# Eight expert bodies written out in a row instead of a loop over pairs of experts

## The chip, the cores and the metric

The kernel runs on one core of one Trainium2 chip. The metric is the device time of one execution in microseconds, lower being better. Before the change it is 2193.56 us, the median of three runs (2193.51 to 2196.91).

## The reference, cut to what matters

The program is a two-layer hybrid backbone over 256 latent tokens and 256 context tokens of width 1024, all in fp32. The second layer ends in a mixture of experts: each token is sent to two of eight experts, and each expert is a SwiGLU with an inner width of 3584. The part that matters here, in words of the reference's sizes:

```
D_MODEL = 1024
N_EXPERTS = 8
TOP_K = 2
FF_EXPERT = 3584
# per expert e, for the tokens routed to it:
#   h = silu(x @ w1[e]) * (x @ w3[e])      (1024 -> 3584)
#   y = h @ w2[e]                          (3584 -> 1024)
# out token = sum over its two experts of gate * y
```

The three weight matrices of one expert are 1024 x 3584 twice and 3584 x 1024 once in fp32, 14.7 MB each, so 352 MB are read for the eight experts.

## The kernel before, in words

Everything ahead of the experts (conditioning, both attentions, DeltaNet, the dense SwiGLU, the SSD, the router) is straight code and is not touched. `experts(0)` then handles up to 128 tokens of every expert; `experts(1)` stands behind a run-time test, `nc.If(full > P)`, for the case in which an expert got more than 128 tokens. In the profiled execution the test is false and only its branch is run.

Inside `experts(r)` each engine has its own program, and they meet only at semaphores:

- An expert is cut into `NB` = 7 chunks of 512 inner columns. Per chunk six transfers of 1 MB bring weights: `load(sp, kind, e, c)` issues two of them for each of the three kinds (w1, w3, w2) on SyncE's queue. They land in the six slots `RAW[0..5]`; a slot is loaded again as soon as TensorE has used it (`s_used[kind]`).
- ScalarE rounds each landed half to a high part (`high`, line 132), VectorE subtracts it to get the low part (`low`, line 136). Every product is then three fp32r matmuls (high-high, high-low, low-high).
- TensorE does per chunk `up` for w1 (24 matmuls, lines 2708 to 2710), `turn` (4 transposes of the gated product of the chunk before, line 2718), `up` for w3 (24 matmuls), in chunks 4 and 5 `gather` (4 transposes of the next expert's tokens each, line 2450), and `down` for w2 of the chunk before (24 matmuls, lines 2739 to 2741). That is 540 matmuls and transposes per expert.
- ScalarE also does the silu (2797), the high part of the turned product (2778), and once an expert `copy_y` (2784). VectorE also does the gating product (2847) and the low part of the turned product (2832), for which `down` waits.
- GpSimd fetches the next tokens (2437) and stores an expert's result (2823), half a MB each. Its eight experts are written out already; it has no loop.

The order of the experts on TensorE, ScalarE, VectorE and SyncE is set by `over_experts`. Experts 0 and 7 are written out, because the first and the last differ in their waits. Experts 1 to 6 are three turns of a hardware loop (`eng.Fori`) with two bodies in it. One such loop runs on each of the four engines, so each engine has two taken branches back to the loop's start, between experts 2 and 3 and between experts 4 and 5, and falls out of the loop after expert 6. Inside the loop an expert's number is a pair `(p, 1)` or `(p, 2)` of a loop register and an offset. Semaphore values and weight addresses that depend on it are computed by register instructions as the loop runs (`at`, `at_expert`); outside of it they are constants.

Of the kernel before, what the change touches and what calls it, by code (L numbers as in the profile page):

```python
# [33 lines left out]
E, FE = 8, 3584  # L34
# [15 lines left out]
def build(nc, t, out):  # L50
    with ExitStack() as ctx:
# [14 lines left out]
        def rounded(v):  # L66

            width, parts = twins[v.tensor.name]
            for a, b, twin in parts:
                if a <= v.offset < b:  # L70
                    return bass.AP(tensor=twin, offset=v.offset - a, ap=[[b - a, v.ap[0][1]]] + [list(x) for x in v.ap][1:])
# [36 lines left out]
        def cut(at, *shape):  # L108
            n = 1
            for s in shape:  # L110
                n *= s
            v = ar[:, at:at + n]
            if len(shape) == 1:
                return v
            names = "abcd"[:len(shape)]
            return v.rearrange(f"p ({' '.join(names)}) -> p {' '.join(names)}", **dict(zip(names, shape)))
# [2226 lines left out]
        NB = FE // 512  # L2343
# [3 lines left out]
        def half_view(v, kind):  # L2347
            return v.rearrange("p (k f) -> p k f", k=4) if kind < 2 else v.rearrange("p (j n) -> p j n", j=2)
# [12 lines left out]

        def at(e, times, add):

            return times * e + add if isinstance(e, int) else 2 * times * e[0] + (times * e[1] + add)

        def parity(e):
            return (e if isinstance(e, int) else e[1]) % 2

        def at_expert(v, e):
            return v[:, bass.ds(at(e, 1, 0), 1)] if not isinstance(e, int) else v[:, e:e + 1]  # L2370

        def over_experts(eng, body):

            body(0)
            with eng.Fori(0, E // 2 - 1) as p:
                body((p, 1))
                body((p, 2))
            body(E - 1)

        def is_first(e):  # L2380
            return isinstance(e, int) and e == 0

        def is_last(e):
            return isinstance(e, int) and e == E - 1

        def turns_before(e, add=0):
            return 2 + add if is_first(e) else at(e, 9, add + 1)

        def turn_bank(e, i):
            return 4 + (i if is_first(e) else parity(e) + 1 + i) % 2

        def gathers(c, last):

            return [c - 4] if c in (4, 5) and not last else []

        def slot(kind, e, n, h):

            return h if kind == 2 and is_last(e) and n == NB - 1 else 2 * kind + h  # L2400

        def experts(r):
# [8 lines left out]
            def load(sp, kind, e, c):  # L2411

                src = at_expert((w1e, w3e, w2e)[kind], e).rearrange("p a k f -> p (a k) f")
                for h in range(2):
                    part = src[:, 4 * h:4 * h + 4, c * 512:c * 512 + 512] if kind < 2 else src[:, 4 * c + 2 * h:4 * c + 2 * h + 2, :]
                    s = slot(kind, e, c, h)
                    if s != 2 * kind + h:
                        sp.wait_ge(s_used[0], 2 * NB * E - 1 + h)
                    elif not (isinstance(e, int) and NB * e + c == 0):
                        sp.wait_ge(s_used[kind], at(e, 2 * NB, 2 * c + h - 1))  # L2420
                    sp.dma_start(half_view(RAW[s], kind), part).then_inc(s_w[s], 16)

            def high_weights(act, kind, e, n):
                for h in range(2):
                    s = slot(kind, e, n, h)
                    act.wait_ge(s_w[s], at(e, 16 * NB, 16 * (n + 1)) if s == 2 * kind + h else 16 * NB * E + 16)
                    high(act, HIGH[s], RAW[s]).then_inc(s_hi[kind], 1)
# [25 lines left out]
            def gathered_high(act, e, i, g, q, modulated):  # L2453
                act.wait_ge(s_ms, turns_before(e, i + 1))
                for k in range(4):
                    kk = 4 * g + k
                    ins = act.activation(xl[q][:, kk, :], quad(turn_bank(e, i))[:, k, :], ACT.Identity,
                                         bias=shift1[:, kk:kk + 1], scale=scale1[:, kk:kk + 1])
                ins.then_inc(s_vx, 1)
                act.wait_ge(s_vx, modulated + 1)  # L2460
                act.activation(rounded(xh[q][:, 4 * g:4 * g + 4, :]), xl[q][:, 4 * g:4 * g + 4, :], ACT.Copy).then_inc(s_mh, 1)
# [8 lines left out]
            if r == 0:  # L2470
# [9 lines left out]
                def front_sp(sp):  # L2480
                    ssd_sp(sp)
                    sp.wait_ge(s_yd, 8)
                    sp.dma_start(wr, t["moe_router"].rearrange("(k p) e -> p k e", p=P)).then_inc(s_wr, 16)
                    load(sp, 0, 0, 0)
                    sp.wait_ge(s_y, 4)
                    load(sp, 1, 0, 0)
                    load(sp, 2, 0, 0)
# [190 lines left out]
            with nc.Block() as block:  # L2678
                @block.sync
                def _(sp):  # L2680
                    front_sp(sp)

                    def body(e):
                        first = is_first(e)
                        for c in range(1 if first else 0, NB):
                            load(sp, 0, e, c)
                            load(sp, 1, e, c)
                            if c:
                                if not (first and c == 1):
                                    load(sp, 2, e, c - 1)  # L2690
                            else:
                                load(sp, 2, e - 1 if isinstance(e, int) else (e[0], e[1] - 1), NB - 1)
                    over_experts(sp, body)
                    load(sp, 2, E - 1, NB - 1)

                @block.tensor
                def _(pe):
# [46 lines left out]
                    def body(e):  # L2744
# [3 lines left out]
                        for c in range(NB):  # L2748
# [16 lines left out]
                            if lagged:  # L2765
                                down(e, i_turn, c - 1)
                    front_pe(pe)
                    over_experts(pe, body)
                    turn(E - 1, NB, NB - 1)
                    down(E - 1, NB, NB - 1)  # L2770

                @block.scalar
                def _(act):
                    def turned_high(e, i, n):
                        act.wait_ge(s_ms, turns_before(e, i + 1))
                        if not (isinstance(e, int) and NB * e + n < 2):
                            act.wait_ge(s_used[2], at(e, 2 * NB, 2 * n - 2))
                        act.activation(rounded(prodTh[:, (parity(e) + n) % 2, :]), bank[turn_bank(e, i)][:, :], ACT.Copy).then_inc(s_mh, 1)

                    def copy_y(e):  # L2780
                        act.wait_ge(s_used[2], at(e, 2 * NB, 0))
                        act.wait_ge(s_yfree, at(e, 1, 0))
                        for half in range(2):
                            ins = act.activation(ysb[:, half * 512:half * 512 + 512], bank[6 + half][:, :], ACT.Copy)
                        ins.then_inc(s_yc, 1)

                    def body(e):
                        first, last = is_first(e), is_last(e)
                        i = 0
                        for c in range(NB):  # L2790
                            if not (first and c == 0):
                                turned_high(e, i, c - 1)
                                i += 1
                            act.wait_ge(s_used[0], at(e, 2 * NB, 2 * c + 2))
                            if not (first and c < 2):
                                act.wait_ge(s_pr, at(e, NB, c - 1))
                            act.activation(silu_h[:, (parity(e) + c) % 2, :], bank[(parity(e) + c) % 2][:, :], ACT.Silu).then_inc(s_sl, 1)
                            if not (last and c == NB - 1):
                                high_weights(act, 0, e, c + 1)
                                high_weights(act, 1, e, c + 1)  # L2800
                            if c == 0 and not first:
                                copy_y(e)
                            for g in gathers(c, last):
                                gathered_high(act, e, i, g, 1 - parity(e), at(e, 2, 2 + g))
                                i += 1
                            high_weights(act, 2, e, c)
                    front_act(act)
                    over_experts(act, body)
                    turned_high(E - 1, NB, NB - 1)
                    copy_y(E)  # L2810

# [183 lines left out]
```

## Time and profile before

| | before |
|---|---|
| median of 3 runs | 2193.56 us (2193.51 to 2196.91) |
| span of the profiled execution | 2196.3 us |
| TensorE matmul busy | 2040.0 us (93%), 10598 instructions |
| VectorE busy | 1394.3 us (63%) |
| ScalarE busy | 1164.8 us (53%) |
| bytes moved | 507.12 MB |
| mean granted TensorE clock | 0.967 |
| experts' part of the span | about 1190 to 2166 us |

The span runs from the first to the last instruction of the one profiled execution; no separate time is listed for that execution, and its span is 2.7 us above the median. Busy time counts matmuls, activations and the like; register, branch and semaphore instructions are not in it. "Idle before" is the time in which an engine had nothing running ahead of an instruction, with what released it; "issue" means that nothing the profile shows released it. A granted clock of 1.00 stands for 2.4 GHz.

### The profile page before, as it was taken

Reading aid. Unit: us, or ns where it says so; the run is one execution under the profiler, and the core shown is the slowest. Engines: PE = TensorE matmul, PEld = TensorE weight load, DVE = VectorE, ACT = ScalarE, POOL = GpSimd, SP = SyncE. Lnnn points to the kernel's source line nnn. Section 1 sums busy time; section 2 is a strip of 40 time slices with the busy share of each in tenths; the row PEclk is TensorE's granted clock in tenths of the full one; section 3 lists DMA queues with packets and bytes.
Section 4 is the critical chain, followed back from the end, with each engine's and each line's share of the span. In section 5 each row is a group of like instructions: output and inputs, shape, how many; then the busy total and the mean of one; then the engine's idle time right before and its main releaser. Section 6 shows DMA issues by size and latency. Waiting matters only on the chain. (4 is left out here: it accounts for less than half of the span.)

```text
span 2196.3 us, 26857 instructions
## 1 busy us (share of the span) xinstructions
PE 2040.0 (93%) x10598; PEld 1664.0 (76%) x10598; DVE 1394.3 (63%) x1327; ACT 1164.8 (53%) x1349; POOL 204.6 (9%) x225
## 2 busy tenths in 40 slices
PE   3999998999999999989897999999999999999994
PEld 1667657998888888878576788888788878888783
DVE  3562276336522232468664888888888888888884
ACT  3221255544422222353544777777677777777673
POOL 0001014511100000008111000000000000000001
PEclk8999989999999999999897999999999999999997
DMA  8667410012374423230115999999999999999993
GB/s 299 243 233 292 167 59 18 1 44 92 118 253 147 115 77 115 77 117 20 61 56 215 350 373 372 378 382 375 349 368 379 375 355 374 377 379 368 372 350 142
DMA packets 246502, 507.12 MB, mean 231 GB/s; under 512 B 12126, under 2 KB 80919, under 8 KB 239975
## 3 DMA queue, kind: packets, MB, share of 16 engines
q1 hardware_dynamic: 242919, 491.17, 62.1%
q0 software_dynamic: 3456, 14.16, 1.7%
q8 instruction: 92, 1.51, 0.3%
q14 instruction: 35, 0.29, 0.0%
HBM read 485.34 MB, written 19.96 MB: 230 GB/s over the span
## 5 line engine op out<-in xcount | busy, mean ns | idle before, releaser
L136 DVE TENSOR_TENSOR arena_r<-arena,arena_r 128x2048 fp32r<-128x2048 f32 (+1 forms) x432 | 916.7, 2134 | 353.3 <-ACT arena_r L132 352.6
L132 ACT ACTIVATE arena_r<-arena 128x2048 fp32r<-128x2048 f32 (+1 forms) x432 | 768.1, 1791 | 331.7 <-DMA arena<-in_moe_w 243.1
L2710 PE MATMUL bank<-arena_r,gate_rows_r 128*128 128x512 f32 x896 | 350.5, 391 | 0.0
L141 PE MATMUL bank<-hT_r,arena_r 128*128 128x512 f32 (+3 forms) x696 | 266.0, 382 | 15.2 <-DVE arena_r L136 12.6
L2708 PE MATMUL bank<-arena_r,arena_r 128*128 128x512 f32 x672 | 267.6, 398 | 1.3 <-DVE arena_r L136 1.3
L142 PE MATMUL bank<-catT_r,arena_r 128*128 128x512 f32 (+3 forms) x696 | 263.7, 379 | 0.0
L143 PE MATMUL bank<-hT_r,arena_r 128*128 128x512 f32 (+3 forms) x696 | 263.6, 379 | 0.0
L2709 PE MATMUL bank<-arena_r,arena_r 128*128 128x512 f32 x672 | 261.9, 390 | 0.0
L2710 PEld LDWEIGHTS bank<-arena_r,gate_rows_r 128*128 128x128 f32 x896 | 168.6, 188 | 36.0
L2739 PE MATMUL bank<-arena_r,hT_r 128*128 128x512 f32 x448 | 178.5, 399 | 14.0 <-DVE catT_r L2832 13.4
L2741 PE MATMUL bank<-arena_r,catT_r 128*128 128x512 f32 x448 | 175.6, 392 | 0.0
L2740 PE MATMUL bank<-arena_r,hT_r 128*128 128x512 f32 x448 | 175.4, 391 | 0.0
L141 PEld LDWEIGHTS bank<-hT_r,arena_r 128*128 128x128 f32 (+2 forms) x696 | 131.6, 189 | 49.2 <-DVE arena_r L136 13.1
L143 PEld LDWEIGHTS bank<-hT_r,arena_r 128*128 128x128 f32 (+2 forms) x696 | 131.4, 189 | 25.9
L142 PEld LDWEIGHTS bank<-catT_r,arena_r 128*128 128x128 f32 (+2 forms) x696 | 131.5, 189 | 24.9
L2708 PEld LDWEIGHTS bank<-arena_r,arena_r 128*128 128x128 f32 x672 | 126.4, 188 | 26.7 <-DVE arena_r L136 2.5
L2709 PEld LDWEIGHTS bank<-arena_r,arena_r 128*128 128x128 f32 x672 | 126.5, 188 | 24.6
L2739 PEld LDWEIGHTS bank<-arena_r,hT_r 128*128 128x128 f32 x448 | 84.6, 189 | 37.7 <-DVE catT_r L2832 19.8
L1939 ACT ACTIVATE arena<-bank 128x512 f32<-128x512 f32 x22 | 13.2, 598 | 165.6 <-PE bank L143 165.6
L2708 PE MATMUL bank<-arena_r 128*128 128x512 f32 x224 | 88.4, 395 | 11.0 <-issue 4.8
L2741 PEld LDWEIGHTS bank<-arena_r,catT_r 128*128 128x128 f32 x448 | 84.5, 189 | 18.0
L2740 PEld LDWEIGHTS bank<-arena_r,hT_r 128*128 128x128 f32 x448 | 84.6, 189 | 16.7
(417 smaller groups left out, 2845.7 us busy)
## 6 DMA issues: line engine op xcount, KB each, us to landing
arena<-in_moe_w SPq DMA_DIRECT2D x336, 1024.0 KB, 5.9
gate_rows<-in_ada_w SPq DMA_DIRECT2D x40, 1024.0 KB, 7.6
arena<-in_ffn_w SPq DMA_DIRECT2D x44, 512.0 KB, 5.1
arena<-in_ev_w_in SPq DMA_DIRECT2D x14, 1024.0 KB, 5.5
arena<-in_ffn_w SPq DMA_DIRECT2D x11, 1024.0 KB, 4.9
arena<-in_od_w_in SPq DMA_DIRECT2D x9, 1024.0 KB, 5.4
arena<-in_ada_w SPq DMA_DIRECT2D x8, 1024.0 KB, 17.6
expert_rows_in<-ada_bias_rows SPq DMA_DIRECT2D x8, 1024.0 KB, 7.4
```

Source lines behind the costliest of these rows:

```text
L132: return act.activation(rounded(hi), v, ACT.Copy)
L136: return dve.tensor_tensor(rounded(v), v, rounded(hi).bitcast(F32), ALU.subtract)
L141: pe.matmul(acc, xh_, wh_, start=start, stop=False)
L142: pe.matmul(acc, xh_, wl_, start=False, stop=False)
L143: return pe.matmul(acc, xl_, wh_, start=False, stop=stop)
L1939: act.activation(sl[:, n % 2, :], bank[n % 2][:, :], ACT.Silu).then_inc(s_sl, 1)
L2708: pe.matmul(out_bank, hi, wh[:, k, :], start=(kk == 0), stop=False)
L2709: pe.matmul(out_bank, hi, wl[:, k, :], start=False, stop=False)
L2710: mm = pe.matmul(out_bank, lo, wh[:, k, :], start=False, stop=(kk == KD - 1))
L2739: pe.matmul(bank[6 + half][:, :], hi, wh[:, j, o], start=st, stop=False)
L2740: pe.matmul(bank[6 + half][:, :], hi, wl[:, j, o], start=False, stop=False)
L2741: mm = pe.matmul(bank[6 + half][:, :], lo, wh[:, j, o], start=False, stop=sp_)
```

## The change

`over_experts` becomes a plain sequence of eight bodies. With that the expert's number is a plain integer everywhere, so the helpers lose their register forms. The same loads, activations, vector operations and matmuls are issued in the same order on every engine, with the same semaphores and the same values to wait for.

```diff
         def at(e, times, add):
-            return times * e + add if isinstance(e, int) else 2 * times * e[0] + (times * e[1] + add)
+            return times * e + add
         def parity(e):
-            return (e if isinstance(e, int) else e[1]) % 2
+            return e % 2
         def at_expert(v, e):
-            return v[:, bass.ds(at(e, 1, 0), 1)] if not isinstance(e, int) else v[:, e:e + 1]
+            return v[:, e:e + 1]
         def over_experts(eng, body):
-            body(0)
-            with eng.Fori(0, E // 2 - 1) as p:
-                body((p, 1))
-                body((p, 2))
-            body(E - 1)
+            for e in range(E):
+                body(e)
         def is_first(e):
-            return isinstance(e, int) and e == 0
+            return e == 0
         def is_last(e):
-            return isinstance(e, int) and e == E - 1
+            return e == E - 1
...
-                    elif not (isinstance(e, int) and NB * e + c == 0):
+                    elif NB * e + c:
                         sp.wait_ge(s_used[kind], at(e, 2 * NB, 2 * c + h - 1))
...
-                                load(sp, 2, e - 1 if isinstance(e, int) else (e[0], e[1] - 1), NB - 1)
+                                load(sp, 2, e - 1, NB - 1)
...
-                        if not (isinstance(e, int) and NB * e + n < 2):
+                        if NB * e + n >= 2:
                             act.wait_ge(s_used[2], at(e, 2 * NB, 2 * n - 2))
```

## Rows read from the trace of the kernel before

**Rows 1.** The page: header, and busy time by engine (us, share, instructions).

```profile
span 2196.3 us, 26857 instructions
PE 2040.0 (93%) x10598; PEld 1664.0 (76%) x10598; DVE 1394.3 (63%) x1327; ACT 1164.8 (53%) x1349; POOL 204.6 (9%) x225
```

**Rows 2.** Stretches from one expert's first gather on PE to the next's.

```profile
core 0: us, PE busy (x) PEld busy (x) DVE busy (x) ACT busy (x) POOL busy (x), PEclk, DMA share, GB/s
1266.87:1387.84 120.97, 119.15 (x542) 98.03 (x541) 105.04 (x59) 91.71 (x69) 1.09 (x2) 1.00 1.02 374
1387.84:1507.11 119.27, 119.10 (x541) 98.04 (x540) 103.78 (x59) 91.10 (x68) 1.07 (x2) 1.00 1.02 379
1507.11:1631.80 124.69, 119.70 (x541) 97.90 (x540) 105.55 (x60) 91.81 (x69) 1.07 (x2) 1.00 0.99 363
1631.80:1751.64 119.84, 119.22 (x541) 98.02 (x540) 104.02 (x59) 91.17 (x68) 1.07 (x2) 1.00 1.02 377
1751.64:1875.71 124.07, 119.73 (x542) 97.88 (x541) 105.56 (x59) 91.84 (x69) 1.06 (x2) 1.00 0.99 364
1875.71:1995.34 119.63, 118.99 (x542) 98.10 (x540) 103.42 (x58) 91.25 (x68) 1.06 (x2) 1.00 1.02 377
```

**Rows 3.** Waits of PE in the experts' part, 1190 to 2172 us.

```profile
engine line waited for: us in total, times, longest us
PE bank L2739 <- DVE catT_r L2832: 13.4, 13, 2.3
PE bank L2708 <- issue: 4.8, 4, 1.8
PE bank L2708 <- DVE arena_r L136: 4.6, 3, 3.2
PE bank L2739 <- issue: 0.6, 1, 0.6
```

**Rows 4.** PE in order of time where the loop first turns back.

```profile
1542.72 0.50 PE L2739 MATMUL bank<-arena_r,hT_r 128*128 128x512 f32 x1 [0.91 <-DVE catT_r L2832]
...
1547.84 0.39 PE L2740 MATMUL bank<-arena_r,hT_r 128*128 128x512 f32 x1
1548.07 0.39 PE L2741 MATMUL bank<-arena_r,catT_r 128*128 128x512 f32 x1
1549.43 0.49 PE L2708 MATMUL bank<-arena_r 128*128 128x512 f32 x1 [0.98 <-issue]
...
1551.15 0.39 PE L2709 MATMUL bank<-arena_r 128*128 128x512 f32 x1
1551.38 0.39 PE L2710 MATMUL bank<-arena_r,gate_rows_r 128*128 128x512 f32 x1
1553.57 0.50 PE L2708 MATMUL bank<-arena_r 128*128 128x512 f32 x1 [1.80 <-issue]
...
1598.06 0.50 PE L2739 MATMUL bank<-arena_r,hT_r 128*128 128x512 f32 x1 [1.30 <-DVE catT_r L2832]
```

**Rows 5.** PE in order of time where the loop turns back again.

```profile
1792.79 0.39 PE L2741 MATMUL bank<-arena_r,catT_r 128*128 128x512 f32 x1
1793.64 0.49 PE L2708 MATMUL bank<-arena_r 128*128 128x512 f32 x1 [0.46 <-issue]
...
1795.59 0.40 PE L2710 MATMUL bank<-arena_r,gate_rows_r 128*128 128x512 f32 x1
1797.53 0.50 PE L2708 MATMUL bank<-arena_r 128*128 128x512 f32 x1 [1.55 <-issue]
```

**Rows 6.** DMA queues, 1546 to 1557 us: packets, MB, share of 16 engines.

```profile
q8 instruction: 3, 0.05, 1.6%
```

**Rows 7.** The same, 1226 to 1300 us, in expert 0.

```profile
q8 instruction: 3, 0.05, 0.3%
```

**Rows 8.** The same, 1200 to 1516 us and then 1516 to 2124 us.

```profile
q8 instruction: 11, 0.18, 0.2%
q14 instruction: 6, 0.05, 0.0%
...
q8 instruction: 26, 0.43, 0.3%
```

**Rows 9.** PE in order of time in experts 1 and 7: other waits of `down`.

```profile
1354.09 0.50 PE L2739 MATMUL bank<-arena_r,hT_r 128*128 128x512 f32 x1 [1.46 <-DVE catT_r L2832]
...
2084.05 0.50 PE L2739 MATMUL bank<-arena_r,hT_r 128*128 128x512 f32 x1 [2.25 <-DVE catT_r L2832]
```

**Rows 10.** Waits of ACT and SP in the experts' part, 1190 to 2172 us.

```profile
ACT arena_r L132 <- DMA arena<-in_moe_w: 243.1, 259, 3.7
...
SPq L2421 <- PE bank L2710: 522.8, 221, 7.1
SPq L2421 <- PE bank L2741: 271.4, 108, 6.5
```

## The prediction

> **What bounds the kernel now.** I read the page first: TensorE's matmuls cover 93% of the span [rows 1], so I looked for what interrupts them in the part that the change touches. I cut that part at the same point of each expert, the start of its first gather, since TensorE does exactly 540 matmuls and transposes between two such points. The reader is to see two kinds of stretch in the first column [rows 2]. Those that cross from expert 1 to 2, 3 to 4 and 5 to 6, inside a turn of the loop, take 119.27, 119.84 and 119.63 us (mean 119.58), and TensorE is busy nearly all of it. Those that cross from 2 to 3 and from 4 to 5, where the loop turns back, take 124.69 and 124.07 us with the same matmuls at the same granted clock of 1.00. The one from 0 to 1, where straight code enters the loop, takes 120.97. So the experts are bound by TensorE's issue of matmuls, one per 0.23 us (1548.07 less 1547.84 [rows 4]), plus a few gaps.
>
> The waits name the gaps [rows 3]: 13.4 us for VectorE's low part of the turned product, and 4.8 us in four pieces on `up` (L2708) with no releaser at all. In order of time the four pieces are two pairs, one pair at each turning back [rows 4, 5]. In each pair TensorE stops at the first matmul of the new expert, runs on for 9 matmuls, and stops again. The transfers say what it may be: three packets of queue q8, which carries instructions, fall into the 11 us around the first pair [rows 6], where the same queue brings three in 74 us of expert 0 without any stop [rows 7]. Two stops and three fetches in quick succession (0.05 MB, 16 KB each) look like code that is fetched anew because the stream jumped back. TensorE fetches all the time, then (26 packets in 608 us [rows 8]); only at the jump is it not ahead.
>
> The other bound is near. The transfers run at 374 to 379 GB/s in the stretches without a jump and at 363 and 364 with one [rows 2], and ScalarE waits 259 times, 243.1 us in all, for a load, while SyncE waits for TensorE to free a slot [rows 10]. It is a ring of six slots that both sides nearly fill.
>
> **The change part by part.** (1) The two taken branches on TensorE go. Each stop is the distance between two starts less the ordinary 0.23. First turn [rows 4]: 1549.43 - 1548.07 - 0.23 = 1.13, and 1553.57 - 1551.38 - 0.23 = 1.96. Second turn [rows 5]: 1793.64 - 1792.79 - 0.23 = 0.62, and 1797.53 - 1795.59 - 0.23 = 1.71. Together 5.42 us, all of it on the engine that sets the end. Straight code takes its fetches without a stop [rows 7], so I remove all of it.
>
> A rule of the Trainium skill speaks against so much. Its page Advanced Engine Details and Errata, section Control Flow Timing, gives a compare-and-branch as about 108 ns. By that figure two branches would be worth an estimated 0.2 us and the median would stay at about 2193.3; the trace does not agree as far as the stops are due to the branch, since they sum to 3.09 us at the first turn alone.
>
> (2) The stretches with a turn are longer than the others by 5.11 and 4.49, 9.60 us together [rows 2]. That is the upper bound. What is above 5.42, 4.18 us, stands in waits of `down` for L2832, such as 0.91 ahead of the first turn and 1.30 in the second chunk after it [rows 4]. The first comes before the jump, so the jump cannot cause it. The second has counterparts where nothing jumped back: 1.46 in expert 1 and 2.25 in expert 7 [rows 9], both larger. By the nearest rows these waits stay, so I take little of the 4.18. The lower end for this part is nothing, the upper 4.18; I take 0.6, for register work below and for whatever of the waits was due to the late restart.
>
> (3) Register instructions for wait values and addresses go from four engines. Between expert 0, which has none, and the loop, which has them, the pace of TensorE does not differ beyond the gaps named (120.97 against 119.58, the slower one being the one half outside the loop [rows 2]). On SyncE they stand between the release of a slot and the next load, but SyncE waits 794.2 us in total, 2.4 us a time [rows 10], so its issue is not late by much; only the start of a load could move by a fraction of that. Bounds: nothing, and the part of the 13.4 us [rows 3] that better-timed loads would save, which is within the 4.18 above or similar to it. I take nothing beyond the 0.6.
>
> (4) What is added is code. ScalarE, VectorE and SyncE fetch theirs by q14: six packets until 1516 us, then none at all until 2124 [rows 8], so after their first turn these loops ran from code already on the engine. Written out, experts 3 to 6 have to be fetched. Six packets for the stretch of experts 1 and 2 make about 12 for the four others, 0.1 MB against 223 MB that move in that time: no bandwidth. Their cover is that a block is fetched ahead of need in straight code, as TensorE's are [rows 7]. If that cover is gone for these engines, see the third rival. (5) The run-time test behind the experts jumps over a longer body. All engines took that branch before too, and a jump past a longer piece is the same jump: nothing.
>
> Sum: 5.42 + 0.6 = 6.0 us. The profiled execution goes from 2196.3 to 2190.3 us of span. It lies 2.7 above the median shown; the same difference applied to the median gives 2193.56 - 6.0 = 2187.6 us.
>
> **The rivals.** *All of the longer stretches goes.* The waits beside the turns are late loads whose ring was disturbed by the stops, and with even running every stretch takes about 119.58. For it: the two classes of stretch do not overlap [rows 2]. Against it: the wait ahead of the turn, and those of experts 1 and 7. Gain 9.6, time 2184.0.
>
> *The gain is given back in the ring.* The loads are the hidden bound. Without the stops TensorE comes to each slot sooner, finds it not yet landed and rounded, and waits in `down` or `up` for what it no longer waits for at the jump. For it: transfers busy at 1.02 of the 16 engines, and ScalarE waiting for 259 of the loads [rows 2, 10]. Against it: in the stops the transfers did not catch up but fell to 363 GB/s, and stretches without a turn hold 119.6 us with hardly an idle moment. If each turn's stretch came down to only 122 instead of 119.58, the gain would be 2.7 + 2.1 = 4.8; if half of the 5.42 came back as waits, it is 2.7 and the time 2190.9. From a gain below 4.4 this is no change (0.2% of 2193.56 is 4.4 us, about what a measurement of this kernel can tell from none).
>
> *Slower: the other engines stop at their code.* If ScalarE and VectorE halt at each fetched block as TensorE does after a jump, by 0.62 to 1.96 us, and all of it reaches TensorE, the 12 new fetches cost 7.4 to 23.5 us against 5.42 gained. At the middle, 1.1 each, that is 13.2 - 5.4 = 7.8 slower, 2201.4. It decides from 0.45 us per fetch that reaches TensorE (5.42 / 12), and shows as slower beyond 0.2% from 0.8. Against it: the stretch from 1 to 2 lies within the time of the six such fetches, and at 119.27 us it is the shortest of all [rows 2].
>
> *The stops are not the jump's.* They would come with any crossing between a body of this length and the next, fetched the same way in straight code. Against it: the crossings 1 to 2, 3 to 4 and 5 to 6 have none. Time 2193.5. With it goes the rule of the 108 ns above, which ends at the same time.
>
> **How the numbers follow.** The forecast (gain of 4.4 to 7.5, 2186.1 to 2189.2) has 0.50, all of the longer stretches 0.18, given back in the ring 0.19 (nearly all of it within 0.2%), stops not the jump's 0.05, the other engines' code 0.08. Faster by over 0.2%: 0.50 + 0.18 = 0.68. Within 0.2%: 0.19 + 0.05, of which 0.01 goes to slower, 0.23. Slower: 0.08 + 0.01 = 0.09. The range reaches down to the rival of 9.6 (2184.0, with 0.5 below it for how runs scatter) and up through most of the ring rival, to a gain of 1.8: 2183.5 to 2191.8. Outside remain the slower case, the unchanged one and the last part of the ring rival, 0.18.
>
> **What would show it.** In the changed trace: (1) no `up` released by "issue" between experts, and q8 with about one packet in 25 us, as in expert 0, right through the crossings; (2) the stretches from 2 to 3 and 4 to 5 at about 121 to 122 us, the others as before; (3) `down` still waiting some 13 us in all for L2832; (4) q14 with about 12 packets between 1516 and 2124 us, and no wait of ScalarE or VectorE with "issue" at them. The prediction is wrong if waits of `down` or `up` grow by more than 1 us per crossing, or if TensorE stops at block boundaries of straight code.

## The result, and the profile after

The changed kernel takes 2181.89 us (median of 7 runs, 2177.86 to 2187.1) against 2193.56 us before (7 runs, 2189.59 to 2197.62). The ratio is 0.9951, with a 95% interval of 0.9937 to 0.9964, so 10.7 us are gained, or 7.9 to 13.8. (The two medians differ by 11.7 us; gains are given by the ratio from here on.) The forecast was a gain of 6.0 us and a range that ended at 2183.5; the median lies 1.6 us below that end.

The page's first lines (answering to [rows 1]) show the same matmuls in 18.0 us less span, and some 1000 instructions fewer, which is the register work:

```profile
span 2178.3 us, 25870 instructions
PE 2031.8 (93%) x10598; PEld 1660.7 (76%) x10598; DVE 1395.1 (64%) x1327; ACT 1164.6 (53%) x1349; POOL 204.6 (9%) x225
```

Line numbers in the experts are lower by 3 from here on: L2705 to L2707 are `up`, L2736 to L2738 `down`, L2829 the low part of the turned product. The stretches from one expert's first gather to the next's answer to [rows 2]:

```profile
core 0: us, PE busy (x) PEld busy (x) DVE busy (x) ACT busy (x) POOL busy (x), PEclk, DMA share, GB/s
1261.08:1381.63 120.55, 119.14 (x541) 97.96 (x540) 105.49 (x59) 91.87 (x69) 1.09 (x2) 1.00 1.01 375
1381.63:1501.09 119.46, 119.00 (x541) 97.91 (x540) 104.04 (x59) 90.99 (x68) 1.07 (x2) 1.00 1.02 378
1501.09:1620.60 119.51, 119.17 (x542) 97.89 (x541) 104.86 (x59) 91.50 (x68) 1.07 (x2) 1.00 1.02 378
1620.60:1741.76 121.16, 119.12 (x541) 97.96 (x540) 105.47 (x59) 91.98 (x69) 1.07 (x2) 1.00 1.01 373
1741.76:1861.36 119.60, 119.02 (x541) 97.97 (x540) 103.86 (x59) 90.98 (x68) 1.07 (x2) 1.00 1.02 378
1861.36:1981.81 120.45, 119.16 (x541) 97.96 (x540) 105.16 (x59) 91.53 (x69) 1.06 (x2) 1.00 1.02 375
```

The third and the fifth, which had a turning back in them, fell from 124.69 and 124.07 to 119.51 and 119.60. The fourth and the sixth grew by 1.32 and 0.82 us. TensorE's waits from 1190 to 2172 us (answering to [rows 3]) have no "issue" left in them, and `down` waits 10.0 us where it waited 13.4:

```profile
engine line waited for: us in total, times, longest us
PE bank L2736 <- DVE catT_r L2829: 10.0, 12, 1.7
PE bank L2705 <- DVE arena_r L136: 3.2, 1, 3.2
```

Where experts 2 and 3 meet, the last `down` and the first `up` follow each other at 0.23 us (answering to [rows 4]):

```profile
1541.13 0.39 PE L2737 MATMUL bank<-arena_r,hT_r 128*128 128x512 f32 x1
1541.35 0.39 PE L2738 MATMUL bank<-arena_r,catT_r 128*128 128x512 f32 x1
1541.58 0.39 PE L2705 MATMUL bank<-arena_r 128*128 128x512 f32 x1
1541.81 0.39 PE L2706 MATMUL bank<-arena_r 128*128 128x512 f32 x1
```

And the instruction queues from 1516 to 2124 us (answering to [rows 8]) bring 22 packets for TensorE instead of 26, and 8 for the other engines instead of none:

```profile
q8 instruction: 22, 0.36, 0.2%
q14 instruction: 8, 0.07, 0.0%
```

**How to compare two profiles here.** The 18 us between the two spans are not all the change's. TensorE reaches its first `down` (the wait at 1216.30 us before, at 1210.56 after) 5.7 us sooner, in code that the change does not touch. That part moves from profile to profile, with a loop or without: its first `down` starts at 1209.2 us in the last kernel of the table below, which has both jumps, and at 1214.9 in the one above it, which has none. So I compare one stretch, from the start of that first `down` matmul to the start of the last matmul of expert 7: 1216.30 to 2165.82 is 949.5 us before, 1210.56 to 2148.45 is 937.9 after. The table has it for every kernel that was profiled. "Stops" are gaps between starts of matmuls at the first matmuls of an expert's `up`, less the ordinary 0.23 us; "waits" are the same at `down`; both count only gaps over 0.25 us.

| kernel | jumps on TensorE | stretch, us | stops | waits | ratio to before (95%) |
|---|---|---|---|---|---|
| before | 2 | 949.5 | 5.4 | 14.0 | 1 |
| before again | 2 | 947.2 | 4.3 | 14.5 | |
| only TensorE keeps its loop | 2 | 948.0 | 4.6 | 14.8 | 0.9999 (0.9985 to 1.0014) |
| the full change | 0 | 937.9 | 0 | 10.7 | 0.9951 (0.9937 to 0.9964) |
| the full change again | 0 | 941.9 | 0 | 13.7 | |
| only TensorE written out | 0 | 941.5 | 0 | 13.2 | 0.9960 (0.9947 to 0.9973) |
| written out, register values | 0 | 940.0 | 0 | 11.9 | 0.9967 (0.9952 to 0.9983) |
| the same again | 0 | 941.1 | 0 | 12.4 | |
| loops with a branch hint | 2, fetched ahead | 942.1 | 0 | 13.1 | 0.9969 (0.9948 to 0.9991) |
| one jump | 1 | 940.3 | 2.0 | 10.7 | 0.9969 (0.9953 to 0.9984) |
| seven hops forward | 7 | 950.8 | 6.6 | 15.0 | 1.0002 (0.9985 to 1.0020) |
| full change, VectorE's new order | 0 | 926.5 | 0 | 1.5 | 0.9877 (0.9853 to 0.9901) |
| the same with register values | 0 | 926.8 | 0 | 1.5 | 0.9887 (0.9868 to 0.9905) |
| loops of before, VectorE's new order | 2 | 939.2 | 8.5 | 1.9 | 0.9944 (0.9924 to 0.9964) |

### The profile page after: what moved, and what is told of

The parts are those of the page before. It is cut to its first block and busy times, and to the rows that moved or that the text cites. A ratio compares the mean times of both kernels' runs of the same rounds, so it can differ in the third digit from the quotient of the medians.

```text
span 2178.3 us, 25870 instructions
## 1 busy us (share of the span) xinstructions
PE 2031.8 (93%) x10598; PEld 1660.7 (76%) x10598; DVE 1395.1 (64%) x1327; ACT 1164.6 (53%) x1349; POOL 204.6 (9%) x225
## 5 line engine op out<-in xcount | busy, mean ns | idle before, releaser
L2707 PE MATMUL bank<-arena_r,gate_rows_r 128*128 128x512 f32 x896 | 351.0, 392 | 0.0
L141 PE MATMUL bank<-hT_r,arena_r 128*128 128x512 f32 (+3 forms) x696 | 265.5, 381 | 15.7 <-DVE arena_r L136 13.1
L2705 PE MATMUL bank<-arena_r,arena_r 128*128 128x512 f32 x672 | 267.5, 398 | 0.0
L2707 PEld LDWEIGHTS bank<-arena_r,gate_rows_r 128*128 128x128 f32 x896 | 169.2, 189 | 36.4
L2736 PE MATMUL bank<-arena_r,hT_r 128*128 128x512 f32 x448 | 177.5, 396 | 10.1 <-DVE catT_r L2829 10.0
L2738 PE MATMUL bank<-arena_r,catT_r 128*128 128x512 f32 x448 | 174.6, 390 | 0.0
L2705 PEld LDWEIGHTS bank<-arena_r,arena_r 128*128 128x128 f32 x672 | 126.5, 188 | 24.4
L2736 PEld LDWEIGHTS bank<-arena_r,hT_r 128*128 128x128 f32 x448 | 84.1, 188 | 32.8 <-DVE catT_r L2829 15.8
L1939 ACT ACTIVATE arena<-bank 128x512 f32<-128x512 f32 x22 | 13.2, 598 | 166.3 <-PE bank L143 166.3
L2738 PEld LDWEIGHTS bank<-arena_r,catT_r 128*128 128x128 f32 x448 | 84.1, 188 | 18.0
L2705 PE MATMUL bank<-arena_r 128*128 128x512 f32 x224 | 88.9, 397 | 6.4 <-DVE gate_rows_r L136 3.3
```

The source lines that it names most:

```text
L141: pe.matmul(acc, xh_, wh_, start=start, stop=False)
L1939: act.activation(sl[:, n % 2, :], bank[n % 2][:, :], ACT.Silu).then_inc(s_sl, 1)
L2705: pe.matmul(out_bank, hi, wh[:, k, :], start=(kk == 0), stop=False)
L2707: mm = pe.matmul(out_bank, lo, wh[:, k, :], start=False, stop=(kk == KD - 1))
L2736: pe.matmul(bank[6 + half][:, :], hi, wh[:, j, o], start=st, stop=False)
L2738: mm = pe.matmul(bank[6 + half][:, :], lo, wh[:, j, o], start=False, stop=sp_)
```

## The experiments

The first four ask which engine and which part of the loop costs the time.

**Only TensorE written out.**

```diff
         def over_experts(eng, body):
+            if str(eng.engine).endswith('PE'):
+                for e in range(E):
+                    body(e)
+                return
             body(0)
             with eng.Fori(0, E // 2 - 1) as p:
```

> Only TensorE's program is written out; ScalarE, VectorE and SyncE keep their loops. Fetch theory (all of the gain comes from TensorE's two jumps, the stops themselves and what they upset in the ring of loads): the two pairs of stops at the first matmuls of experts 3 and 5 are gone and the ratio is that of the full change, about 0.995. Register theory (about half of the gain comes from register work and jumps on the other three engines): the stops are gone, but only about 5.4 us are gained, ratio about 0.9975.

2182.98 us, ratio 0.9960 (0.9947 to 0.9973). The stops are gone with three loops still in place, and the gain is 8.8 us. The register theory's 0.9975 lies outside the interval.

**Only TensorE keeps its loop.** The same edit with `not` in the condition.

> The reverse: only TensorE keeps its loop, the other three engines are written out. Fetch theory: both pairs of stops stay with 1.1 to 2.0 us each and the time is that of before within 1 us, ratio 0.9995 to 1.0005. Register theory: the stops stay, yet about 5 us are gained elsewhere, ratio about 0.9975, with fewer waits of down for the low part of the turned product.

2193.1 us, ratio 0.9999 (0.9985 to 1.0014). Both pairs of stops stay, and writing out ScalarE, VectorE and SyncE buys nothing. The two runs together put the gain on TensorE. Its waits in that profile, over the same 1190 to 2172 us:

```profile
PE bank L2743 <- DVE catT_r L2836: 13.7, 16, 1.9
PE bank L2712 <- issue: 3.9, 4, 1.6
```

**Written out, but with register values.**

```diff
             body(0)
-            with eng.Fori(0, E // 2 - 1) as p:
+            turn_of = nc.alloc_registers(f"turn{nc.next_id()}", engines=[eng.engine])
+            for j in range(E // 2 - 1):
+                nc.regs_mov(turn_of, j)
+                p = nc.snap(turn_of, min_val=0, max_val=E // 2 - 2)
                 body((p, 1))
                 body((p, 2))
             body(E - 1)
```

> Every engine is written out, so nothing jumps, but experts 1 to 6 still take their wait values and weight addresses from a register that is set ahead of each pair. Fetch theory: no stops and the time of the full change, ratio about 0.995. Register theory: no stops, but the time stays about 5 us above that of the full change, ratio about 0.9975.

2185.6 us, ratio 0.9967 (0.9952 to 0.9983). That overlaps the full change's interval and also holds the register theory's 0.9975, so by time alone it is undecided. The version with register values and VectorE's new order, further below, says more.

**The loops kept, with the branch's target fetched ahead.**

```diff
-            with eng.Fori(0, E // 2 - 1) as p:
+            with nc.Fori(0, E // 2 - 1, engines=[eng.engine], hint_back_edge=True) as p:
```

2186.0 us, ratio 0.9969 (0.9948 to 0.9991). TensorE's waits, 1190 to 2172 us:

```profile
PE bank L2739 <- DVE catT_r L2832: 13.1, 13, 1.9
PE bank L2708 <- DVE arena_r L136: 3.0, 2, 2.7
```

```profile
L2375 PEldq COMPARE_BRANCH  x3: 83/4160/4744, 1544.3 to 2031.7; - x3
L2375 SPq COMPARE_BRANCH  x3: 40/50/54, 1531.1 to 2019.3; - x3
L2375 ACTq COMPARE_BRANCH  x3: 40/45/45, 1555.4 to 2042.2; - x3
L2375 DVEq COMPARE_BRANCH  x3: 50/56/69, 1557.4 to 2044.2; - x3
```

With the target fetched ahead:

```profile
L2375 PEldq COMPARE_BRANCH  x3: 87/380/446, 1541.3 to 2024.0; - x3
```

A taken branch lasts 4.2 and 4.7 us on TensorE and 0.04 to 0.07 us on the three other engines, whose loops fetch nothing after their first turn [rows 8]; with its target fetched ahead it lasts 0.4 us on TensorE too. The first stop of each pair is what is left of it; the second, 9 matmuls on, has no branch of its own. At the first turn the branch starts at 1544.3 us and ends 4.74 us later; the last matmul ahead of it starts at 1548.07 [rows 4], so matmuls already queued cover the first 3.7 us and about 1 us is idle. The Trainium skill, Runtime: NRT & Kernel Launch, section Instruction fetch mechanics, says that a taken branch out of the window of code at hand forces a fetch before execution goes on; this run and the three packets of [rows 6] agree.

The next ones ask what one jump costs with all that it upsets.

**One jump.**

```diff
-            with eng.Fori(0, E // 2 - 1) as p:
+            with eng.Fori(0, E // 2 - 2) as p:
                 body((p, 1))
                 body((p, 2))
-            body(E - 1)
+            for e in range(E - 3, E):
+                body(e)
```

> The loop on all four engines makes two turns (experts 1 to 4), and experts 5 to 7 are written out: one jump instead of two. Stops-only theory (a jump costs what its two stops last): one pair of stops stays, about 2.7 to 3.1 us, and the time is 2.7 below before. Theory of stops and ring (a jump also brings waits of down beside it, some 4 to 5 us in all per jump): the time lies halfway between before and the full change, ratio about 0.9975.

2187.43 us, ratio 0.9969 (0.9953 to 0.9984), with 2.0 us of stops. Both 0.9975 and the stops-only 0.9988 were possible answers; the second is outside the interval. But its stretch, 940.3 us, lies among those without any jump, so the profile does not show the half that the jump should have left. On a jump's side effects it is inconclusive.

**Seven hops.** The full change, and ahead of each of experts 1 to 7 on TensorE:

```diff
+        def hop(pe):
+            never = nc.alloc_registers(f"never{nc.next_id()}", engines=[pe.engine])
+            nc.regs_mov(never, 0)
+            with nc.If_eq(never, 1):
+                for _ in range(1100):
+                    pe.matmul(bank[6][:, :], rounded(xh[0][:, 0, :]), rounded(HIGH[0][:, 0:512]), start=True, stop=True)
...
             for e in range(E):
+                if e and str(eng.engine).endswith("PE") and not in_second[0]:
+                    hop(eng)
                 body(e)
```

> The full change, and on TensorE alone, ahead of each of experts 1 to 7, a taken branch forward over 1100 matmuls that are never run: seven jumps where before had two, nothing else altered. Stops-only theory: 7 pairs of stops, 0.6 to 2 us each, 2.7 us a pair, so about 19 us above the full change. Theory of stops and ring: 4 to 5 us a jump, 28 to 35 us above the full change, with the stretch of every expert at about 124 us. If the stops belong to going back and not to any jump: the time of the full change.

2194.77 us, ratio 1.0002 (0.9985 to 1.0020). Its waits with "issue", 1190 to 2172 us:

```profile
PE bank L2716 <- issue: 5.4, 7, 1.6
```

All seven jumps stop TensorE, though they go forward, once each. But a hop forward has one stop where a turn back had two, 0.94 us on average (6.6 / 7), and by ratios the seven cost 11.2 us over the full change (2193.56 x (1.0002 - 0.9951)), or 10.1 by the stretch against the mean of the versions without jumps: 1.4 to 1.6 us a hop. Of the 10.1 us the stops are 6.6, and 2.5 are more waits of `down` (15.0 against 12.5 on average without jumps). Both theories had priced a hop too high by taking the turn's two stops.

**Before again**, for its profile.

> The kernel before once more, for its profile alone. If the waits of down for the low part of the turned product belong to the jumps, they sum to about 16 us again, with 1 us ahead of each turning back; if they scatter by chance, the sum moves by several us and the waits ahead of the turn are gone.

This one execution took 2195.5 us. The waits sum to 14.5 us, and the ones ahead of the turns are there again (1.09 and 1.40 us at 1544.4 and 1788.7). With the third profile that has the loop on TensorE there are three with two jumps, 947.2 to 949.5 us, and they do not overlap the six without a stop, 937.9 to 942.1. Ahead of the first turn the wait of `down` is 1.1 to 1.3 us in all five profiles of the old order with a stop there (seven hops and one jump included), and 0.4 to 0.7 in the six without a stop. Ahead of the second there is no such split: 0.6 to 1.4 us with a stop, nothing to 1.6 without. How a jump could act on a wait ahead of it no run shows.

**VectorE's new order.** The full change, and the low part of the turned product is taken between the two halves of w2 (its call at the head of each chunk goes, which the cut leaves out):

```diff
                             low_weights(dve, 1, e, c + 1)
...
-                            low_weights(dve, 2, e, c)
+                            low_half(dve, 2, e, c, 0)
+                            if c < NB - 1:
+                                turned_low(e, i, c)
+                                i += 1
+                            elif e < E - 1:
+                                turned_low(e + 1, 0, -1)
+                            else:
+                                turned_low(E - 1, NB, NB - 1)
+                            low_half(dve, 2, e, c, 1)
```

> The full change, and VectorE takes the low part of the turned product between the two halves of w2 instead of behind both, so it is ready up to 2.3 us sooner. If those waits of down (12 us in the profile of the full change) are on the path that sets the end, nearly all of them go and the ratio falls from 0.995 to about 0.990. If the loads are the real bound, the waits return at the halves of w2 or in up, and the ratio stays 0.995.

2169.61 us, ratio 0.9877 (0.9853 to 0.9901): the fastest kernel of the study, 27 us below before by the ratio and 24 by the medians. It is easiest to see on VectorE in expert 1, in order of time. Before, the product (L2832) stands behind both halves of w2 and ends at 1354.04:

```profile
1348.52 2.29 DVE L136 TENSOR_TENSOR arena_r<-arena,arena_r 128x2048 fp32r<-128x2048 f32 x1 [0.25 <-ACT arena_r L132]
1351.14 2.29 DVE L136 TENSOR_TENSOR arena_r<-arena,arena_r 128x2048 fp32r<-128x2048 f32 x1 [0.33 <-ACT arena_r L132]
1353.35 0.69 DVE L2832 TENSOR_TENSOR catT_r<-bank,hT_r 128x512 fp32r<-128x512 f32 x1
```

With the new order it stands ahead of the second half, and follows ScalarE's high part at once:

```profile
1344.01 2.29 DVE L136 TENSOR_TENSOR arena_r<-arena,arena_r 128x2048 fp32r<-128x2048 f32 x1 [0.27 <-ACT arena_r L132]
1347.09 0.69 DVE L2832 TENSOR_TENSOR catT_r<-bank,hT_r 128x512 fp32r<-128x512 f32 x1 [0.79 <-ACT hT_r L2778]
```

VectorE now idles 0.79 us there, and `down` hardly ever waits: one wait of `down` is left of some dozen, the last one of the program. The loads were not the bound, then; at 377 GB/s over the first 120 us of the stretch they keep up with a TensorE that never waits:

```profile
1213.10:1333.00 119.90, 119.90 (x547) 99.25 (x547) 106.95 (x60) 91.47 (x69) 1.09 (x2) 1.00 1.02 377
```

**The loops of before with that order**, to see what a jump costs where nothing else waits. The edit is the one above, made to before.

> The loop of before on all engines, with VectorE's new order of the run before this one. In that order down never waited, so a jump has nothing to push. If part of a jump's cost is waits of down that it brings about in the ring of loads, only the stops remain here: the stretch from the first down to the last matmul is 926.5 us of the straight version plus the 4.3 to 5.4 us of two pairs of stops, about 931, and the ratio about 0.990. If a jump costs 4 us whatever stands around it, the stretch is 934.5 and the ratio 0.9915.

Both expectations failed. 2181.51 us, ratio 0.9944 (0.9924 to 0.9964), and a stretch of 939.2 us, 12.4 to 12.7 above its two straight twins' 926.8 and 926.5. The stops are larger (8.5 us in all), and TensorE's clock falls after them:

```profile
1536.99 0.39 PE L2744 MATMUL bank<-arena_r,catT_r 128*128 128x512 f32 x1
1539.27 0.49 PE L2711 MATMUL bank<-arena_r 128*128 128x512 f32 x1 [1.90 <-issue]
...
1540.30 0.39 PE L2712 MATMUL bank<-arena_r 128*128 128x512 f32 x1
1540.53 0.48 PE L2713 MATMUL bank<-arena_r,gate_rows_r 128*128 128x512 f32 x1
1540.81 0.63 PE L2711 MATMUL bank<-arena_r 128*128 128x512 f32 x1
1541.23 0.63 PE L2712 MATMUL bank<-arena_r 128*128 128x512 f32 x1
```

After an idle 1.90 us the matmuls soon start 0.43 us apart instead of 0.23, which is the lower of the two clock levels, 1.2 GHz (granted clock 0.50 from 1540.7 to 1547.5 us); with the second turn it happens again, and the slow matmuls account for 3.0 us. So a jump costs more, not less, where TensorE is otherwise never held up. The branch instructions show where the larger first stop of each pair comes from:

```profile
L2375 PEldq COMPARE_BRANCH  x3: 83/5560/5664, 1533.3 to 2019.2; - x3
```

The two taken ones last 5.6 and 5.7 us, where those of the three profiles of the old order with both jumps last 4.2 to 4.7. Queued matmuls cover the same time of them as before: here the first branch starts at 1533.3 us and the last matmul ahead of the stop at 1536.99, again 3.7 us later. The fetch itself takes longer, then; why is open.

**The new order with register values.** The same edit made to the version with register values.

> All engines written out with VectorE's new order, but experts 1 to 6 take wait values and addresses from a register. With no waits of down to scatter, the stretch shows what register work costs by itself. If nothing: 926.5 us again, ratio 0.9877. If it is what sets the full change apart from the other versions without jumps: 2 to 3 us more, 929, ratio 0.989.

2170.58 us, ratio 0.9887 (0.9868 to 0.9905), stretch 926.8 against 926.5. Where nothing scatters, the profile with register work is 0.3 us longer; the ratios, 0.9887 and 0.9877, do not tell the two apart.

**The full change again, and register values again**, for their profiles.

> The full change once more, for its profile. Its first profile had the shortest stretch from first down to last matmul, 937.9 us with 12.1 us of stops and waits in it, against 940.0 to 942.1 in the three other versions without jumps. If that is chance, this one lies anywhere from 938 to 942; if constants in place of register values are worth it, it is at 938 again.

> Written out with register values once more, for its profile. By chance: the stretch is anywhere from 938 to 942 us. If register work costs 2 us: 940 or above again.

941.9 and 941.1 us of stretch; the executions took 2186.3 and 2187.97 us. So the full change's first profile, 937.9, was a short one by chance, and the versions without jumps cannot be told apart by their stretch. The waits of `down` also sum to the same, 12.5 us on average, in the three of the six profiles without a stop that have constants on TensorE and in the three with register values, though they fall at other places: one near 1590 us lasts 0.3 to 0.6 us with constants and 1.4 to 1.5 with register values, and one near 1710 us 1.8 to 2.5 with constants and 0.4 to 1.1 with register values. The full change's waits, 1190 to 2172 us, this time:

```profile
PE bank L2736 <- DVE catT_r L2829: 12.5, 15, 1.6
```

## Why the prediction was right in its mechanism and wrong in its size

**The stops are a fetch after TensorE's jump: right**, shown from three sides: written out on TensorE alone they go, with TensorE's loop alone they stay, and with the target fetched ahead they go although the branch is still taken. The rival "the stops are not the jump's" falls with that; no version with the two jumps unhinted had less than 4.3 us of stops. The 108 ns that the Trainium skill gives for a compare-and-branch (Advanced Engine Details and Errata, section Control Flow Timing) do not size TensorE's jumps here: its taken branches between experts last 4.2 to 5.7 us, while those of the other three engines, at 0.04 to 0.07 us, stay below the figure.

**Their size, 5.42 us, was one execution's.** Two more profiles with the loop give 4.3 and 4.6; the mean of three is 4.8.

**The step that failed is part (2), where the prediction held that "By the nearest rows these waits stay" and took 0.6 us of the 4.18.** By the means of the table, three profiles with two jumps (948.2 us) and six without a stop (940.7), the change is worth 7.5 us in the stretch, of which 4.8 are stops. The term that was taken as 0.6 is 2.7. About 1.9 of it is waits of `down` (14.4 against 12.5); the rest is small gaps and some matmuls at the lower clock. The two stretches with a turn, which the prediction expected at 121 to 122 us, came to 119.5 and 119.6. The reasoning was that such a wait of 1.46 us also stood in expert 1, far from any jump. That is true, and most of the waits did stay, but single waits were compared where their sum had to be. The other ground, that the wait ahead of the first turn cannot be the jump's, does not hold up either: it was 1.1 us or more in every profile with a stop there and 0.7 or less in every one without, by a path that stays open.

**From 7.5 to the measured 10.7 no term is found.** With both terms as measured the forecast would have been 2186.1 us, still inside the range, so the mis-sized term alone does not explain the miss. The interval's lower end is 7.9, and the three other timed versions without a stop and with the old order gained 6.8 to 8.8, and the full change's one later execution took 2186.3 us. I take the difference for scatter, which is argued and not shown. The range allowed 0.5 us for how runs scatter, while seven runs of one kernel spread over 8 to 9 us; if it is scatter, that allowance is what put the median outside.

**The rivals.** "All of the longer stretches goes" gave 2184.0 and came nearest to the median, partly by luck, since the stretch shows 7.5 us and not its 9.6. In the first profile after, the two stretches with a turn did fall to 119.5 and 119.6, but two others grew by 2.1 us together, so it did not hold as stated. "The gain is given back in the ring" is refuted: `down` waits less and not more, and the run with VectorE's new order shows that the loads keep up with a TensorE that does not wait at all. "The other engines stop at their code" is refuted too: 8 packets came for them, not 12, ScalarE and VectorE never wait with "issue", and writing out these engines alone did not move the time (0.9999, within 3 us either way).

**Parts (3), (4), (5)** held: register work is worth nothing that can be measured (926.8 against 926.5), and so is the added code. The longer jump at the run-time test costs nothing that shows: from the last matmul of the experts to the end it is 29.9 to 30.5 us in the three profiles with two jumps and 29.7 to 31.2 in the six without a stop.

## What to carry to other kernels

A hardware loop whose body outgrows the code that an engine holds, as TensorE's did here, stopped that engine at each taken branch. A pair of waits without a releaser at the first instructions of a body, with a burst of instruction packets and a branch instruction of some microseconds, is how it looks; write the body out, or keep the loop and have the target fetched ahead. The loops that fit, those of the other three engines, cost nothing that could be measured and need not have been touched. And where the engine that sets the end waits a dozen times for a short operation that queues behind a long one, look at the queue's order first: here that was worth more than the loop.

## What the runs showed of the hardware that was not expected

- One added instruction at the top of each turn removed all four stops, 4.8 us on average, with the loops in place.
- A jump back stopped TensorE twice, 9 matmuls apart; a jump forward over 1100 matmuls only once. Why is open.
- In the last loop version two stops of 1.90 and 2.00 us idle were each followed by the lower clock; the one of 1.80 us in [rows 4] was not. Waits go either way too: the 2.25 us in [rows 9] was followed by 3.4 us at a granted clock of 0.50, and one of 2.29 us at 1707.5 us with only TensorE written out was not.
- Ahead of each taken branch that was not fetched ahead, queued matmuls ran on for 3.6 to 3.8 us after it had begun, so a branch of 4.2 us stopped TensorE for only some 0.4 us.
- The full change's stretch of some 940 us differs by 4 us between its two profiles, 3.0 of them in waits of `down`; with those waits gone, two versions agreed within 0.3 us.
